# Two token-mixed Strassen groups per squared-ReLU layer, and token mixing on GpSimd, in a one-core transformer kernel

**Trace summary.** The page is one execution under the profiler, slowest core; times in us unless marked ns, Lnnn a source line. Parts: engine busy times, 40 slices in busy tenths (PEclk is TensorE's granted clock), DMA queues, the critical chain, the costliest instruction groups (busy, mean ns, idle before and its releaser), DMA issues.

```text
span 1990.1 us, 30335 instructions
## 1 busy us (share of the span) xinstructions
PE 1934.5 (97%) x12001; PEld 1083.6 (54%) x12001; DVE 1446.9 (73%) x2461; ACT 965.9 (49%) x1677; POOL 144.0 (7%) x105
## 2 busy tenths in 40 slices
PE   9999999999999999999999999999989999999997
PEld 4444444445664884445444854865545544476476
DVE  6979654549987677776579758888866646966877
ACT  4448733434443344346455435455478844634442
POOL 2000000122323102000001000000000000100000
PEclk9989999999999999999999999999999999999999
DMA  7300043312332333420423241335400041424211
GB/s 246 107 1 1 22 146 106 97 54 86 116 124 74 120 116 109 127 62 14 138 60 94 104 162 54 108 105 162 170 1 1 1 127 39 126 86 148 86 64 43
DMA packets 55373, 179.44 MB, mean 90 GB/s; under 512 B 6336, under 2 KB 12096, under 8 KB 54976
## 3 DMA queue, kind: packets, MB, share of 16 engines
q1 hardware_dynamic: 55232, 177.51, 28.3%
HBM read 174.34 MB, written 2.10 MB: 89 GB/s over the span
## 4 chain that ended last, share of the span: by engine, by line
PE 87%; DVE 9%; issue 2%; ACT 2%; DMA 1%; SPq 0%; DVEq 0%; ACTq 0%
PE pS L1253 11%; PE pS L1254 11%; PE pS L1255 11%; PE pS L1319 4%; PE pS L1318 4%; PE pS L1320 4%; PE pS L1549 3%; PE pO L1584 3%; PE pS L1421 2%; PE pS L1422 2%; PE pS L1427 2%; PE pS L1514 2%; PE pT L1514 1%; DVE w_lo L2342 1%; PE pT L1253 1%
## 5 line engine op out<-in xcount | busy, mean ns | idle before, releaser
L2342 DVE SCALAR_TENSOR_TENSOR w_lo<-w_raw,w_hi 128x1024 f16<-128x1024 f32 (+2 forms) x384 | 469.1, 1234 | 77.2 <-ACT w_hi L1834 43.5
L1834 ACT ACTIVATE w_hi<-w_raw 128x1024 f16<-128x1024 f32 (+3 forms) x383 | 379.6, 1020 | 193.6 <-DVE w_raw L2362 116.8
L1253 PE MATMUL pS<-xx,w_hi 128*128 128x512 f16 x952 | 360.7, 379 | 1.7 <-DVE xx L2377 1.7
L1255 PE MATMUL pS<-xx,w_lo 128*128 128x512 f16 x952 | 360.8, 379 | 0.0
L1254 PE MATMUL pS<-xx,w_hi 128*128 128x512 f16 x952 | 360.7, 379 | 0.0
L1318 PE MATMUL pS<-arena,w_hi 128*128 128x256 f16 x705 | 192.2, 273 | 0.0
L1319 PE MATMUL pS<-arena,w_hi 128*128 128x256 f16 x705 | 192.2, 273 | 0.0
L1320 PE MATMUL pS<-arena,w_lo 128*128 128x256 f16 x705 | 192.2, 273 | 0.0
L1255 PEld LDWEIGHTS pS<-xx,w_lo 128*128 128x128 f16 x952 | 93.1, 98 | 112.5
L1253 PEld LDWEIGHTS pS<-xx,w_hi 128*128 128x128 f16 x952 | 93.2, 98 | 109.3 <-DVE xx L2377 2.5
L1254 PEld LDWEIGHTS pS<-xx,w_hi 128*128 128x128 f16 x952 | 93.1, 98 | 106.7 <-issue 0.7
(11 more groups left out here) (481 smaller groups left out, 3855.8 us busy)
## 6 DMA issues: line engine op xcount, KB each, us to landing
w_raw<-in_w SPq DMA_DIRECT2D x288, 512.0 KB, 4.2
w_raw<-in_w SPq DMA_DIRECT2D x12, 704.0 KB, 4.4
w_raw<-in_w SPq DMA_DIRECT2D x22, 256.0 KB, 3.0
X<-in_x SPq DMA_DIRECT2D x8, 264.0 KB, 7.5
arena<-in_c SPq DMA_DIRECT2D x2, 1024.0 KB, 7.2
out_t<-X SPq DMA_DIRECT2D x16, 128.0 KB, 1.7
arena<-in_h SPq DMA_DIRECT2D x4, 256.0 KB, 13.0
arena<-in_h SPq DMA_DIRECT2D x2, 512.0 KB, 11.2
```

The costliest lines, as they stand in the source:

```text
L1253: pe.matmul(ps, wh, ah, start=f, stop=False)
L1255: mm = pe.matmul(ps, wl, ah, start=False, stop=l)
L1834: act.activation(to_, from_, ACT.Copy, scale=WS).then_inc(hi_split, 1)
L2342: dve.scalar_tensor_tensor(out=lo_[:, a:], in0=from_[:, a:], scalar=WS, in1=hi_[:, a:], op0=ALU.mult, op1=ALU.subtract).then_inc(lo_split, 1)
```

**Timings so far.**

| | before |
|---|---|
| median of 3 runs | 1991.56 us (1989.99 to 1991.77) |
| the profiled execution's own time | 1991.87 us |
| its span | 1990.1 us |
| PE (TensorE matmul) busy | 1934.5 us (97%), 12001 matmuls |
| DVE (VectorE) busy | 1446.9 us (73%) |
| ACT (ScalarE) busy | 965.9 us (49%) |
| POOL (GpSimd) busy | 144.0 us (7%) |
| mean granted TensorE clock | 0.992 |
| chain that ended last | PE 87%, DVE 9%, issue 2%, ACT 2%, DMA 1% |

**Task.**

```python
D_FF_2 = 4 * D_MODEL                       # 4096

def sq_relu_mlp(x, w1, w2):
    h = jax.nn.relu(x @ w1)                # 1024 -> 4096
    return (h * h) @ w2                    # 4096 -> 1024

for layer in range(2):
    ...                                    # mixer: conv + causal attention, then sparse attention
    h = rms_norm_2(x, norm_mlp_pre[layer])
    x = x + rms_norm_2(sq_relu_mlp(h, mlp_w1[layer], mlp_w2[layer]), norm_mlp_post[layer])
```

**Patch.** In the second up half of both layers, output pairs 3 and 6 (of eight) become Strassen groups of seven products, each over four double steps of the contraction (`x_block`: the first four data operands are blocks of the normalized input, the other four its mixes). ScalarE therefore copies the scaled input once more (`upg`), GpSimd mixes it (`mix_x`), ScalarE and VectorE split the mixes (`mixed_x_hi`, `mixed_x_lo`). A group's seven weight factors are three raw blocks and four sums, of which GpSimd forms one and VectorE three. VectorE puts a group's results together and then scales and clips them (`up_group`), ScalarE squares them. In all 16 pairs of both layers the mixing of the hidden tokens moves from VectorE (`mix_tokens`) to GpSimd (`mix_hidden`), and the splits of a pair's mixes are taken one tile later (`mixed_pair_hi`, `mixed_pair_lo`). The `COPIES` table replaces counts passed by hand.

```diff
 FF_STAGES = [(name, kind, 2 * count, KD, 1) if kind == "T" else (name, kind, 1, KD // 2, 1) for name, kind, _, count in FF_PARTS]
 SIX += tuple(name for name, kind, n, _ in FF_PARTS if kind == "T" and n)
 UP_A = 16
+UP_GROUPED = (3, 6)
+
+
+def up_parts(lay):
+
+    parts, p, pairs = [], 0, (KFF2 - UP_A) // 2
+    while p < pairs:
+        if p in UP_GROUPED:
+            parts.append((f"up{lay}bs{p}", "S", p, 1))
+        else:
+            end = min([g for g in UP_GROUPED if g > p] + [pairs])
+            parts.append((f"up{lay}bt{p}" if p else f"up{lay}b", "T", p, end - p))
+        p += parts[-1][3]
+    return parts
+
+
+def up_stages(lay):
+
+    return [(name, kind, 2 * count, KD, 1) if kind == "T" else (name, kind, 1, KD // 2, 1) for name, kind, _, count in up_parts(lay)]
+
+
+SIX += tuple(name for lay in range(2) for name, kind, p, _ in up_parts(lay) if kind == "T" and p)
 
 
 B21, B22, B11, B12, T3, T1, T2, T4 = range(8)
...
         hp, m_at = pair(0, [UP_A // 2, 4 * T])
+        upg, _ = view(2 * 2 * T, [KD // 2, 2 * T])
+        upm, _ = view(UP_A // 2 * 2 * T + 2 * 2 * T, [KD // 2, 2 * T])
+        upt = [a[:, UP_A // 2 - 2:UP_A // 2, :].rearrange("p a (b c) -> p (a b) c", b=2) for a in hp]
...
-            add_weights("dn0as")
-            add_weights("dn0bs")
+
+            def mix_hidden(lay, p):
+
+                pool.wait_ge(hidden, KFF2 * lay + 2 * p + 2)
+                pool.wait_ge(rhs_ready, PL.r[f"h{lay}"] + 2 * p)
+                mix(src[:, :, :].rearrange("p a b -> p (a b)"), sums).then_inc(tokens_mixed, 1)
+
+            def mix_x(lay, p):
+
+                pool.wait_ge(up_scaled, KD * lay + 2 * p + 2)
+                mix(upg[:, p, :], upm[:, p, :]).then_inc(up_mixed, 1)
+
+            def mlp(lay):
+
+                for p in range(UP_A // 2):
+                    if p == UP_A // 2 - 2:
+                        add_weights(f"dn{lay}as", 0, 1)
+                    mix_hidden(lay, p)
+                add_weights(f"dn{lay}as", 1)
+                for p in range((KFF2 - UP_A) // 2):
+                    if p < 2:
+                        mix_x(lay, 2 * p)
+                        mix_x(lay, 2 * p + 1)
+                    for g in UP_GROUPED:
+                        if max(g - 3, 0) == p:
+                            add_weights(f"up{lay}bs{g}")
+                    if p == (KFF2 - UP_A) // 2 - 2:
+                        add_weights(f"dn{lay}bs", 0, 1)
+                    mix_hidden(lay, UP_A // 2 + p)
+                add_weights(f"dn{lay}bs", 1)
+
+            mlp(0)
             pool.wait_ge(mm_done, PL.out_ms[S["dn0b7"].o0])
             fill(kc1, 0.0)
             for g in range(4):
@@ -1207,8 +1273,7 @@
                 m = st_max[:, :].rearrange("p (h x) -> p h x", x=12)[:, :, 8 + qi]
                 pool.wait_ge(cmp_maxed, n + 1)
                 pool.tensor_tensor(a3, a3, m.unsqueeze(2).broadcast_to([P, 16, NCP]), ALU.add).then_inc(nat_maxed, 1)
-            add_weights("dn1as")
-            add_weights("dn1bs")
+            mlp(1)
...
-            def x1_block(q, op, k):
-
-                if op < 4:
-                    return xa[q][:, 2 * k + op // 2, op % 2 * HT:op % 2 * HT + HT]
-                return x1t[q][:, k, (op - 4) * HT:(op - 3) * HT]
+            def x_block(token_sums):
+
+                def block_of(q, op, k):
+                    if op < 4:
+                        return xa[q][:, 2 * k + op // 2, op % 2 * HT:op % 2 * HT + HT]
+                    return token_sums[q][:, k, (op - 4) * HT:(op - 3) * HT]
+
+                return block_of
...
-                down([S[f"dn{lay}a{n}"] for n in "0s"], hp, PL.r[h], len(GROUPED) + 3 + 6 * lay)
-                for j in range(KFF2 - UP_A):
-                    out_T(S[f"up{lay}b"], j, xr)
-                down([S[f"dn{lay}b{n}"] for n in "0s7"], hp, PL.r[h] + UP_A, len(GROUPED) + 6 + 6 * lay, m)
+                down([S[f"dn{lay}a{n}"] for n in "0s"], hp, PL.r[h])
+                for name, kind, _, _ in up_parts(lay):
+                    s = S[name]
+                    if kind == "T":
+                        for j in range(s.n):
+                            out_T(s, j, xr)
+                        continue
+                    pe.wait_ge(up_lo, KD // 2 * (lay + 1))
+                    for x in range(len(PRODUCTS)):
+                        product(s, 0, x, x_block(upt), COPIES[name], 0, s.k)
+                down([S[f"dn{lay}b{n}"] for n in "0s7"], hp, PL.r[h] + UP_A, m)
...
-            def up_part(s, lay, r, n0):
-
-                for n in range(s.n):
-                    x = n0 + n
-                    out_of(s, n)
-                    act.wait_ge(evicted, s.o0 + n + 1)
-                    if x >= 2:
-                        act.wait_ge(rhs_ready, r + x - x % 2 - 1)
-                    act.activation(src[:, n % 2, :], tmp[:, n % 2, :], ACT.Square, scale=1.0 / WS).then_inc(hidden, 1)
-                    if n % 2:
-                        act.wait_ge(hidden, KFF2 * lay + x + 1)
-                        pair_hi(r + x - 1, [a[:, n // 2, :] for a in hp], KFF1 // 2 + KFF2 // 2 * lay + x // 2 + 1)
+            def square_hidden(lay, x):
+
+                if x >= 2:
+                    act.wait_ge(rhs_ready, PL.r[f"h{lay}"] + x - x % 2 - 1)
+                act.activation(src[:, x % 2, :], tmp[:, x % 2, :], ACT.Square, scale=1.0 / WS).then_inc(hidden, 1)
+
+            def pair_hi(lay, p):
+
+                act.wait_ge(hidden, KFF2 * lay + 2 * p + 2)
+                hi(PL.r[f"h{lay}"] + 2 * p, hp[0][:, p % (UP_A // 2), 0:2 * T], src[:, :, :].rearrange("p a b -> p (a b)"))
+
+            def mixed_pair_hi(lay, p):
+
+                act.wait_ge(tokens_mixed, KFF1 // 2 + KFF2 // 2 * lay + p + 1)
+                hi(PL.r[f"h{lay}"] + 2 * p + 1, hp[0][:, p % (UP_A // 2), 2 * T:4 * T], sums)
+
+            def mixed_x_hi(lay, p):
+
+                act.wait_ge(up_mixed, KD // 2 * lay + p + 1)
+                act.activation(upt[0][:, p, :], upm[:, p, :], ACT.Identity).then_inc(up_hi, 1)
+
+            def up_tile(s, j, lay, x, n=None):
+
+                out_of(s, j)
+                if n in (1, 2, 3, 4):
+                    mixed_x_hi(lay, n - 1)
+                if n != 0 and x % 2 == 0 and x:
+                    mixed_pair_hi(lay, x // 2 - 1)
+                act.wait_ge(evicted, s.o0 + j + 1)
+                square_hidden(lay, x)
+                if x % 2:
+                    pair_hi(lay, x // 2)
+
+            def up_group(s, lay, p):
+
+                ms, tau = s.first_ms[0]
+                split_hi(tau, look=0)
+                act.wait_ge(evicted, s.o0)
+                act.wait_ge(mm_done, ms)
+                act.activation(x1c, pS[:, 0, 0:HT], ACT.Copy).then_inc(first_copied, 1)
+                for x in (0, 1):
+                    out_of(s, x)
+                mixed_pair_hi(lay, p - 1)
+                for x in (3, 5):
+                    out_of(s, x)
+                taken = 2 * len(UP_GROUPED) * lay + 2 * UP_GROUPED.index(p - UP_A // 2)
+                for half in range(2):
+                    act.wait_ge(up_taken, taken + half + 1)
+                    square_hidden(lay, 2 * p + half)
+                pair_hi(lay, p)
 
             def mlp(lay, p_in, h, m):
                 norm_copy(p_in)
-                r = PL.r[h]
-                up_part(S[f"up{lay}a"], lay, r, 0)
-                down([S[f"dn{lay}a{n}"] for n in "0s"], len(GROUPED) + 3 + 6 * lay, 1.0 / WS)
-                up_part(S[f"up{lay}b"], lay, r, UP_A)
-                down([S[f"dn{lay}b{n}"] for n in "0s7"], len(GROUPED) + 6 + 6 * lay, 1.0 / WS, m)
+                for n in range(UP_A):
+                    up_tile(S[f"up{lay}a"], n, lay, n)
+                mixed_pair_hi(lay, UP_A // 2 - 1)
+                down([S[f"dn{lay}a{n}"] for n in "0s"], 1.0 / WS)
+                act.wait_ge(mm_done, PL.out_ms[S[f"dn{lay}as"].o0 + 3 * N_READ - 1])
+                for n in range(KD):
+                    act.activation(upg[:, n // 2, n % 2 * T:n % 2 * T + T], X[:, n, 0:T], ACT.Identity,
+                                   scale=pcol(f"g_mpre{lay}", n)).then_inc(up_scaled, 1)
+                for name, kind, p0, count in up_parts(lay):
+                    s = S[name]
+                    if kind == "S":
+                        up_group(s, lay, UP_A // 2 + p0)
+                        continue
+                    for j in range(s.n):
+                        up_tile(s, j, lay, UP_A + 2 * p0 + j, 2 * p0 + j)
+                mixed_pair_hi(lay, KFF2 // 2 - 1)
+                down([S[f"dn{lay}b{n}"] for n in "0s7"], 1.0 / WS, m)
...
-            mixed = [KFF1 // 2]
-
-            def mix_tokens():
-
-                b = src[:, :, :].rearrange("p a b -> p (a b)")
-                if last_lo[0]:
-                    dve.wait_ge(rhs_ready, last_lo[0])
-                link(dve.tensor_tensor(in_two(sums[:, 0:T]), in_two(b[:, HT:3 * HT]), twice(b[:, 3 * HT:4 * HT]), ALU.subtract))
-                sync()
```

(153 more changed lines are left out.)

**Outcome.** Slower: a run takes 0.74% more time than it did.

The change made the kernel slower: 2005.66 us, median of four runs (2003.18 to 2006.54), against 1991.53 us for the kernel before. The ratio is 1.0074, with a 95% interval from 1.0059 to 1.0089.

A forecast was written before the change was run, and what follows sets the result against it. TensorE was taken to bound the kernel in the up half: 4.76 us saved by four groups, less 0.8 us for the first groups of both layers, gives about 4.0 us saved, so 1987.6 us, range 1986.2 to 1990.2.

The forecast's parts named there:

- TensorE bounds: In the up half TensorE is busy for all 76 us, VectorE 55.8, GpSimd 4.9; only shortening TensorE's sequence counts.
- a group saves 1.19 us: Second up half: a Strassen group takes 9.17 us against 10.36 a pair; two groups in two layers save 4.76 us.
- The tight place: First group of each layer: input scaled only after the down half, four mixes, late low parts; 0.4 us lost per layer.
- Moving the mixes would make room on VectorE: Hidden mixes leaving VectorE shorten no path but make room for the groups' low parts, weight sums, combining and input split.
- GpSimd is ample: In the up half, mixing on GpSimd takes 4.1 us per pair against 10.36 available.
- The strongest way to the other side: Mixed input comes late and VectorE falls behind in all four groups, over 2.5 us each: about 1997 us.

**Why the prediction was wrong.**

The prediction said 1987.6 us, 4 us saved; the kernel took 2005.66 us, 14 us more than before. Pairs are counted from 0, so pair 6 is the seventh of the eight in the second half of the wide product.

**TensorE bounds, and a group saves 1.19 us: right, and too small a part of the story.** Groups without a stop took 9.17 us on TensorE against 10.36 for a plain pair. The step of the plain matmuls, 82.88 us / 384 = 215.8 ns, agrees with the 215.7 ns that the Trainium skill, page "TensorE: Matmul & The Clock Gate", section "Wait — 56ns, not 53.3ns?", gives for 512 columns at 2.4 GHz.

**The tight place would be the first group of each layer, 0.4 us: right for that group.** The group at pair 3 stopped TensorE by 0.55 us in each layer for the mixed input. With that group alone the kernel took 1989.1 against 1989.9 us, ratio 0.9996, a gain too small to be told from none; in its profile each layer is 0.6 us shorter, which is 1.19 less 0.55.

**Moving the mixes would make room on VectorE for what the groups add: this step failed.** It compared sums of busy time (55.8 of 76 us) where the order of one queue decides, and so its sum put the stops at the second groups and at the start of the narrow product at nothing; they came to 6.8 us a layer. Main cause: the group at pair 6 has its results taken by VectorE so late, and so close to the end of the half, that TensorE waits for them and for the last pair at the start of the narrow product. With that group alone the kernel took 2003.8 us (ratio 1.0074, the whole loss); a lone group at pair 5 gave 1.0023, at pair 3 0.9996. What VectorE did in the kernel with the change while and after TensorE ran the second group (1216.09 to 1226.25 us), from its timeline:

```profile
1221.92 1.78 DVE L2461 SCALAR_TENSOR_TENSOR w_lo<-w_raw,w_hi 128x1024 f16<-128x1024 f32 x1 [2.04 <-ACT w_hi L1909]
1223.62 0.41 DVE L3321 SCALAR_TENSOR_TENSOR tmp<-pS,rs 128x256 f32<-128x256 f32 x1
1223.95 4.19 DVE L2461 SCALAR_TENSOR_TENSOR w_lo<-w_raw,w_hi 128x1024 f16<-128x1024 f32 x2
1228.07 0.41 DVE L3325 TENSOR_TENSOR tmp<-pS,tmp 128x256 f32<-128x256 f32 x1
...
1235.64 1.22 DVE L2481 TENSOR_TENSOR w_raw<-w_raw 128x1024 f32<-128x1024 f32 x1
1236.90 1.22 DVE L2483 TENSOR_TENSOR w_raw<-w_raw 128x1024 f32<-128x1024 f32 x1
1238.04 0.42 DVE L3336 TENSOR_TENSOR tmp<-pO,tmp 128x256 f32<-128x256 f32 x1
...
1246.13 0.68 DVE L3309 SCALAR_TENSOR_TENSOR tmp<-pS,rs 128x512 f32<-128x512 f32 x1
...
1253.14 2.27 DVE L2496 SCALAR_TENSOR_TENSOR arena<-sq,arena 128x1024 f16<-128x1024 f32 x1 [2.51 <-ACT arena L1954]
```

The operations of 0.4 us on `pS` and `pO` are the group's results. Between them stand low parts (what is left of an fp32 weight beside its fp16 high part) of full weight units for later products (the plain tiles and the narrow product have units of 1024 columns, the group's have 512), and two weight sums of the narrow product's first group. The last result, L3336, is out at 1238.46 us, 12.2 us after TensorE left the group; it frees the bank in which the narrow product begins, and that starts at 1238.56 us after a wait of 1.79 us that the profile puts down to no releaser ("issue"). The half's last tile, done at 1236.6 us, is taken at 1246.13 us, squared, mixed and split, and its last low part ends at 1255.41 us: TensorE starts at 1255.46 us. With a lone group at pair 3 or 5 the same last result was out 7.3 and 7.0 us after the group, and four or two plain pairs followed in which to work it off. The 4.7 us between 7.0 and the 11.8 of the lone group at pair 6 are the two weight sums (2.5 us) and two low parts that took 4.71 instead of 2.55 us (2.2 us).

With the lone group at pair 6, and with both groups, one of the two low parts ran against a weight sum on GpSimd. In the kernel with the change (the second row is the first of the two low parts shown together above):

```profile
1222.58 3.35 POOL L1169 TENSOR_TENSOR w_raw<-w_raw 128x1024 f32<-128x1024 f32 x1
1223.95 3.05 DVE L2461 SCALAR_TENSOR_TENSOR w_lo<-w_raw,w_hi 128x1024 f16<-128x1024 f32 x1
...
1251.98 2.35 POOL L1169 TENSOR_TENSOR w_raw<-w_raw 128x1024 f32<-128x1024 f32 x1
```

A low part alone takes 1.22 us, that sum alone 2.35 us. The Trainium skill, page "SBUF — State Buffer", section "SBUF: two separate sides", says that a VectorE operation with two SBUF inputs and a GpSimd operation that reads SBUF take turns, one holding the shared ports for its whole length. The trace agrees: the sum that began at 1222.58 us, while a low part ran until 1223.70, took 3.35 us, and the low part begun during it took 3.05 us and ended 1.07 us after it; the next low part, with GpSimd idle, took 1.21 us. The same stands in TensorE's way at the end of the half: the last low part of the last pair, begun at 1253.14 us while GpSimd's next weight sum ran (1251.98 to 1254.33 us), took 2.27 us instead of 1.22, so about 1 us of the wait of 2.98 us is this. With the mixing back on VectorE such a sum met the first step of the last mix, which took 2.65 us instead of 0.68.

**GpSimd is ample: right by busy time, wrong by delay.** Mixing on GpSimd without groups left the time as it was (0.9999). With both groups it does cost: with the mixes of the hidden tokens back on VectorE the kernel took 1998.96 us, ratio 1.0042 instead of 1.0074. A mix on GpSimd took 3.0 to 4.9 us around the second group, against 1.53 on VectorE, and ScalarE, waiting for it in order, copied the second group's first product late (0.8 us wait on TensorE). So it adds to the loss and is not its main cause. How much it adds is less sure than the 6 us between the times: in the stretches with the new stops the profiles differ by 2.1 us (10.0 lost instead of 12.1), and 6.2 us lie between the two layers, where TensorE spent 13.6 us at half clock in the one profile and none in the other.

**The strongest way to the other side, VectorE behind in all four groups by 2.5 us, 1997 us:** the engine was right, the form not. The first groups cost 0.5 us each, the second ones about 6.8 us each in stops. The look-ahead in VectorE's queue is part of that: halving it while a group is drained brought the last result out after 6.7 us, but the kernel only to 2001.7 us (1.0057), since the work put off was in the way behind. Nor is it the place alone: a lone group at pair 5 cost 4 us, groups at pairs 3 and 5 together 16 us (2005.58 us), with a new wait of 2.5 us at the second of them.

Left open: why two of the four runs of the kernel with the lone group at pair 6 took 4 and 6 us more than its profiled one, at a lower mean clock (0.989 and 0.990 against 0.992); how much of the loss at pair 6 comes from the short rest of the half as such, and how much from the weight sums for the narrow product that VectorE and GpSimd form there, since no run changed these sums alone; and how much of the stop for the last pair a shorter weight look-ahead and mixing on VectorE would remove together.

**What to carry to other kernels.**

Before trading TensorE time for work on an engine with room on average, write down that engine's queue around the new work: how long after TensorE leaves a product its last result is out (7 to 12 us here for a 9 us product), and what is the next thing that waits for it. A product with many short results belongs early in a stage, with plain ones behind it (a lone group cost nothing at the fourth pair of eight, 4 us at the sixth, 14 us at the seventh), and a look-ahead counted in units grows in time when the units get larger behind it. Moving an operation to an idle engine also adds its delay to every in-order queue that waits for it, which shows only once these queues are full.

**What the runs showed of the hardware.**

The same wait of TensorE, 2.98 us before the same matmul, was followed in the first layer by a granted clock of 0.50 for 2.5 us (13 matmuls of 256 columns at 0.213 us instead of 0.109), and in the second layer by a clock of 1.00. The busy times in these stretches (start:end, length, then busy time and instructions of PE, PEld, DVE, ACT and POOL, then the granted clock, DMA share and GB/s):

```profile
1255.46:1258.00 2.54, 2.54 (x13) 1.75 (x13) 2.54 (x3) 0.00 (x0) 0.00 (x0) 0.50 0.19 27
...
1925.70:1928.00 2.30, 2.29 (x21) 2.07 (x22) 2.30 (x3) 0.00 (x0) 0.00 (x0) 1.00 0.13 21
```

Half of full speed is the lower of the two levels, 1.2 GHz. In both cases TensorE had been busy with short gaps before; what made the difference no run here shows. In all the profiles of kernels with groups, TensorE waited 2.5 to 3.15 us eleven times in the two stretches from the second up half on; seven of these waits were followed by 0.50 for about 2 us or more, four by 1.00. The lone group at pair 6 had it the other way round from the rows above: 1.00 after 2.90 us in the first layer, 0.50 after 2.91 us in the second.

A stop costs about 0.16 us beyond the wait that the profile shows, whatever its length (0.38 us shown, 0.55 lost; 2.98 shown, 3.14 lost): the overlap of two matmuls' records, which a stop takes away.

VectorE and GpSimd held each other up on operations of two fp32 or fp16 inputs of 1024 columns: 1.22 us grew to 3.05 on VectorE, 2.35 to 3.35 on GpSimd.
